# Products of ones on TensorE ahead of and inside the pair loop of latent attention

### What does this kernel compute?

```python
qf = jnp.concatenate([q_nope, q_rope], axis=-1)
kf = jnp.concatenate([k_nope, jnp.broadcast_to(k_rope[:, :, None], (B, S, MLA_HEADS, QK_ROPE))], axis=-1)
...
s = jnp.einsum('bqhd,bkhd->bhqk', qblk, k).astype(jnp.float32) * scale
s = jnp.where(mask[None, None], s, NEG_INF)
p = jax.nn.softmax(s, axis=-1).astype(v.dtype)
return jnp.einsum('bhqk,bkhd->bqhd', p, v)
```

### Which lines change?

Between the waits for the last two query jobs, TensorE now makes 20 products of ones; and at the end of each step m of the pair loop up to m = 9, six more, into the bank of 6 and 7 that this step's value products don't write. From m = 4 on that bank holds the value products of pair m-4, so the six are preceded by a wait for the a_lo of that pair.

```diff
-                    for j in (w + 8, w + 9):
-                        is_read(pe, j)
+                    is_read(pe, w + 8)
+                    keep_busy(job_banks(w + 8)[:, 3, :], 20)
+                    is_read(pe, w + 9)
                     pe.wait_ge(qf_ready, 4 * nth + 4)
                     pe.wait_ge(kr_ready, nth + 1)
                     m0 = HEADS // 2 * nth
+                    heads0 = k.get("oact")
                     for m in range(HEADS // 2 + 3):
...
                             for e in range(2):
                                 head_out(2 * h + e, mvt, mpt[:, 2 * (h % 2) + e, :], (pt_ready, m0 + h + 1), 6)
+                        if m < HEADS // 2 + 2:
+                            if m >= 4:
+                                pe.wait_ge(oact_ready, heads0 + m - 3)
+                            keep_busy(bk[:, 6 + m % 2, :], 6)
                     pe.wait_ge(oact_ready, k.get("oact"))
```

### Where does the old version spend its time?

The page is one execution under the profiler, slowest core; times in us unless marked ns, Lnnn a source line. Parts: engine busy times, 40 slices in busy tenths (PEclk is TensorE's granted clock), DMA queues, the critical chain, the costliest instruction groups (busy, mean ns, idle before and its releaser), DMA issues.

```text
span 2438.7 us, 37573 instructions
## 1 busy us (share of the span) xinstructions
PE 2262.4 (93%) x14486; PEld 2054.7 (84%) x14486; DVE 1635.7 (67%) x1943; ACT 1216.4 (50%) x1898; POOL 366.2 (15%) x513
## 2 busy tenths in 40 slices
PE   2999999999999995999988999998999799998998
PEld 2998977998999894898866998987987798876987
DVE  6677754767776755766875776775766776654654
ACT  2544455544553454544554554535545554565543
POOL 0111100111121003111000120800210221000210
PEclk9999999999999997999977999999999899988999
DMA  8789872878897951798664578512778378441653
GB/s 326 258 287 325 284 256 91 283 266 319 262 320 257 281 189 43 253 316 284 213 240 143 176 265 277 180 35 87 242 288 247 98 255 287 133 131 54 188 198 104
DMA packets 295522, 532.98 MB, mean 219 GB/s; under 512 B 10065, under 2 KB 185564, under 8 KB 295388
## 3 DMA queue, kind: packets, MB, share of 16 engines
q1 hardware_dynamic: 262396, 358.05, 44.8%
q0 software_dynamic: 32992, 173.09, 20.0%
HBM read 530.00 MB, written 1.11 MB: 218 GB/s over the span
## 4 chain that ended last, share of the span: by engine, by line
PE 83%; DVE 7%; ACT 5%; issue 3%; DMA 2%; SPq 0%; POOL 0%; DVEq 0%; ACTq 0%
PE bk L1340 12%; PE bk L1341 12%; PE bk L1342 12%; PE bk L1239 9%; PE bk L1241 9%; PE bk L1240 8%; PE bk L1391 4%; PE bk L1589 2%; PE bk L1284 1%; DVE w_lo L1706 1%; PE bk L1227 1%; PE bk L1229 1%; PE bk L1228 1%; DVE mod_acc L1725 1%; PE bk L1317 1%
## 5 line engine op out<-in xcount | busy, mean ns | idle before, releaser
L1706 DVE TENSOR_TENSOR w_lo<-raw,w_hi 128x1024 fp32r<-128x1024 f32 (+5 forms) x720 | 833.2, 1186 | 520.9 <-ACT w_hi L791 519.3
L791 ACT ACTIVATE w_hi<-raw 128x1024 fp32r<-128x1024 f32 (+5 forms) x720 | 683.0, 976 | 683.0 <-PE bk L1241 335.7
L1340 PE MATMUL bk<-a_hi,w_hi 128*128 128x256 f32 x2332 | 665.0, 285 | 5.2 <-DVE a_lo L1791 5.2
L1341 PE MATMUL bk<-a_lo,w_hi 128*128 128x256 f32 x2332 | 663.5, 285 | 0.0
L1342 PE MATMUL bk<-a_hi,w_lo 128*128 128x256 f32 x2332 | 663.2, 284 | 0.0
L1340 PEld LDWEIGHTS bk<-a_hi,w_hi 128*128 128x128 f32 x2332 | 451.6, 194 | 6.5 <-DVE a_lo L1791 4.0
L1341 PEld LDWEIGHTS bk<-a_lo,w_hi 128*128 128x128 f32 x2332 | 451.6, 194 | 0.0
L1342 PEld LDWEIGHTS bk<-a_hi,w_lo 128*128 128x128 f32 x2332 | 451.4, 194 | 0.0
L1725 DVE SCALAR_TENSOR_TENSOR mod_acc<-mod_raw,cact,mod_acc 128x1536 f32<-128x1536 f32 x182 | 329.9, 1813 | 35.4 <-DMA mod_raw<-in_ada_w 20.4
L1241 PE MATMUL bk<-w_hi,hid_lo 128*128 128x512 f32 x832 | 327.4, 394 | 0.0
L1239 PE MATMUL bk<-w_hi,hid_hi 128*128 128x512 f32 x832 | 324.3, 390 | 3.0 <-DVE w_lo L1706 3.0
(11 more groups left out here) (341 smaller groups left out, 3221.9 us busy)
## 6 DMA issues: line engine op xcount, KB each, us to landing
raw<-in_ffn_w SPq DMA_DIRECT2D x128, 1024.0 KB, 5.8
mod_raw<-in_ada_w POOLq DMA_DIRECT2D x128, 768.0 KB, 6.2
raw<-in_ffn_w_gu SPq DMA_DIRECT2D x88, 1024.0 KB, 7.6
mod_raw<-in_mod_w POOLq DMA_DIRECT2D x80, 768.0 KB, 6.9
raw<-in_ffn_w_down SPq DMA_DIRECT2D x40, 1024.0 KB, 7.1
first_mod<-in_mod_w SPq DMA_DIRECT2D x16, 768.0 KB, 10.0
raw<-in_sb_w_qkv SPq DMA_DIRECT2D x12, 1024.0 KB, 6.6
raw<-in_conv_w_pw SPq DMA_DIRECT2D x12, 1024.0 KB, 5.5
```

Source lines behind the costliest of these rows:

```text
L791: ins = act.activation(o(w_hi[:, p % OPS, :]), r(raw[:, c % RAWS, :]), ACT.Copy)
L1340: pe.matmul(o, wh, a_hi[:, f, :], start=(f == 0), stop=False)
L1341: pe.matmul(o, wh, a_lo[:, f, :], start=False, stop=False)
L1706: ins = dve.tensor_tensor(o(w_lo[:, p % OPS, :]), r(raw[:, c % RAWS, :]), o(w_hi[:, p % OPS, :].bitcast(F32)), ALU.subtract)
```

### What were the times without the change?

| what | value |
|---|---|
| time of the profiled execution | 2440.32 us |
| span of that execution | 2438.7 us |
| TensorE (PE) busy, share of the span | 2262.4 us, 93% |
| VectorE (DVE) busy, share of the span | 1635.7 us, 67% |
| ScalarE (ACT) busy, share of the span | 1216.4 us, 50% |
| first pair loop: first scores, first matmul behind the loop | 1256.13 us, 1318.70 us |
| granted TensorE clock, 1265 to 1295 us | 0.50 |
| second pair loop: first scores, first matmul behind the loop | 2165.92 us, 2218.67 us |
| granted TensorE clock, 2165 to 2175, 2185 to 2205 us | 0.57, 1.00 |
| start of L2013 in two neighbouring pairs of the second loop | 2192.13 us, 2197.58 us |

### What was expected?

The pair loops were taken as bound by a cycle through VectorE and ScalarE, not by matmuls. Losses of 6 and 18 us (24 us) plus 7 us for the clock gave 2476 us, range 2460 to 2502.

### Faster or slower?

Change in run time: +0.83%.

The changed kernel took 2462.78 us (median of 7 runs, 2459.67 to 2469.14), the kernel before 2444.95 us beside it (median of 7, 2436.69 to 2452.28): a ratio of 1.0083, with an interval of 1.0063 to 1.0103. The change costs about 18 us. The profiled execution of the changed kernel took 2465.49 us (span 2463.9 us), 25.2 us more than the profiled one of before.

A forecast was written before the change was run, and what follows sets the result against it.

The forecast's parts named there:

- 24 us at the full clock: Both latent-attention stages: net loss of some 6 us in the first and some 18 us in the second.
- 7 us for a clock that might fall: Pair loops: added for part of the up to 32 us that half speed after TensorE's idles could cost.
- the main term: Pair loops, from the fifth pair: TensorE waits for a_lo before the next scores; about 8.9 us a pair, not 7.19 and 5.45.
- one costs 0.32 us: Price of one new product on TensorE: 0.32 us, so twenty cost 6.4 us and six add 1.9 us.
- what is left of the 6: First latent-attention stage: the 6 us is its forecast loss, net of what the clock gives.
- the drain: Last pairs of each loop: serialized like the three pairs before, about 2.5 us more.
- up to 32 us at stake: Both stages: idles of some 2.8 us may drop the clock; about 12 us a pair at half speed, up to 32 us more.
- Nothing absorbed later: Stages behind the pair loops: bound by TensorE, so they absorb nothing of the loss.
- The other side: Both loops: products fit wholly into idle time, the clock holds, loops run at the VectorE cycle; kernel near 2432 us.

### Why was the prediction right in its mechanism and too high in its sum?

Forecast were 2476 us (2460 to 2502), 31 us more than before: 24 us at the full clock and 7 us for a clock that might fall. Measured were 2462.78 us, 17.8 us more. The parts below are read from the two stretches around the pair loops, from the last query matmul to the first matmul behind the loop, in one profiled execution of each kernel; there the change cost 22.4 us.

**The main cause.** The six products write the bank that still holds the value products of pair m-4, and so wait until VectorE has read them (its instruction a_lo, which ends 4.41 us after the maximum of pair m began). That wait stands in front of the scores of pair m+1, which before ran ahead of it, so the next maximum comes only behind a_lo, products and scores. With the same products in the same place, but in a bank that needs no such wait, the two stretches took 118.3 us together instead of 145.8 us (123.5 us before), and the kernel 0.9968 of before instead of 1.0083. With the wait kept and no product behind it from step 4 on, the second stretch was still 9.8 us longer than before. This is what was forecast as the main term, and it was shown. Three further kernels between before and the change take it apart:

| step from before to the change | stretches, us | medians, us |
|---|---|---|
| twenty products ahead of the loop, nothing else | -12.3 | -12.2 |
| six more in each step, in a bank that needs no wait for the a_lo | +7.2 | +4.6 |
| the six in the bank that must wait, with twelve more products filling the idle ahead of the wait in the steps 4 to 7 | +14.2 | +17.7 |
| that idle left empty, which is the change | +13.3 | +7.8 |
| sum | +22.4 | +17.8 |

**The pair's length.** Forecast were about 8.9 us a pair at the full clock, from the time to the end of the a_lo, six products of 0.32 us and the scores of two heads (these three come to 8.8 us). Measured were 8.55 us, in every pair from the fifth on once the idle was filled and the clock held. What failed in size is the step "one costs 0.32 us": that was the spacing between one score matmul of 128 columns and the next, larger one, and a product of ones takes 0.24 us. Six take 1.44 us (1.54 us behind a wait) and twenty 4.56 us, not 6.4 us, so the first scores of the second stage came 1.8 us later than before and not some 4 us. The same helper was already called in the kernel before, and its rows there show the right price:

```profile
2240.56 3.73 PE L1273 MATMUL bk<-one 128*128 128x128 f32 x32
```

These are sixteen products, two records each.

**The sum at the full clock.** Forecast were 24 us, 6 in the first stage and 18 in the second. With the idle filled, so that the clock was 1.00 throughout, the two stretches lost 9.1 us (-1.2 and +10.3; the medians 10.1 us). By parts, against before:

| part of the stretch | forecast, first and second stage, us | measured, us |
|---|---|---|
| from the last query matmul to the fifth maximum | -1.6 (what is left of the 6) and +2 | -6.0 and +1.0 |
| three pairs, from the fifth to the eighth maximum | +5.1 and +10.4 | +4.1 and +9.3 |
| the drain, from the eighth maximum to the end | +2.5 and +2.5 | +0.7 and 0.0 |

The terms that failed are three. The full clock over the first four pairs gave back 6.0 us in the first stage, and the forecast left only 1.6 us for it. The drain lost 0.7 us in both stages instead of 5 us; its clock rose from 0.65 and 0.67 to 1.00, and what the waits cost there and what the clock gave isn't shown apart. And the terms of the second stage come to 14.9 us, where 18 us were put down. The wrong price of a product accounts for 2.1 us in the pairs and about 1 us at the start.

**The clock.** That idles of some 2.8 us would let the clock fall was forecast, with up to 32 us at stake, and 7 us were added for it. In the steps 4 to 7 of the change the idles were 2.06 to 3.04 us, TensorE went at half speed behind seven of these eight, and the pairs that this touched took 10.1 to 11.8 us (forecast were about 12). It cost 13.3 us in the profiled executions and 7.8 us by the medians; the profiled execution of the change lay 2.7 us above the median of its runs, the one with the idle filled 1.4 us below. So the 7 us were about right by the medians and too low for these executions; why the two measures differ isn't shown.

**How far the range was luck.** With the idle filled the kernel took 2454.92 us, which lies below the range. The sum at the full clock was more than twice too high, and 2462.78 us lies in the range, 2.8 us above its lower end, only with the clock's fall on top.

**Nothing absorbed later.** Of the 25.2 us between the two profiled executions 22.4 us lie in the two stretches and 3.2 us between them, and 0.3 us were gained behind the second: the later stages gave nothing back, as forecast. What made up the 3.2 us stays open.

**The other side.** If the products had only filled idle time with the clock held, about 2432 us were forecast. The kernel with the six in the bank that needs no wait, which held the clock at 1.00 through the scores of both loops, took 2436.8 us: that way was open but for some 5 us, and it was closed by the bank that the six were given. The kernel with the twenty products alone took 2432.2 us, but that it met the number is chance, as it has no six and its clock fell to 0.55 in the first loop.

### What carries over to other kernels?

Filler work on an engine that runs its queue in order needs its operands and its output free at the moment at which it is issued: a wait in front of filler is a wait in front of all that follows, and here a wait that formerly stood behind the next scores moved ahead of them. Give filler a destination that the next real instruction waits for anyway (here the bank of the next scores), and look at where the cycle of the loop closes before asking whether the engine has idle time. Then ask whether the loop needs it at all: the lowest median here is that of the kernel with the twenty products ahead of the loop and none inside it. A higher granted clock is no proof of gain: 0.85 and 0.95 around the two loops instead of 0.66 and 0.87 went with 18 us more.

### What was not expected of the hardware?

- Two idles of the same 3.04 us, one pair apart in the second loop after the change, had different ends: behind the first the six products took 1.54 us to the next start, behind the second 2.86 us. In the kernel that kept the wait and left out the six behind it, scores ran at half speed from the start behind an idle of 1.73 us, but there the clock was at half speed before the idle too.
- The way back differs as much. Before the change TensorE was busy without a gap from 1256.1 us to 1301.8 us in the first loop, and its matmuls went at half speed until about 1299 us (granted clock 0.50 from 1265 to 1295 us); in the second loop they came back to full speed after about 13 us (2166.6 to 2179.9 us). With six products in each step, six products at half speed (from 2211.18 us) were already followed by scores at the full clock (from 2214.63 us). The Trainium skill, "TensorE: Matmul & The Clock Gate", section "HAM oscillation — how this bites in real kernels", describes a loop that waits in each pass and then starts each pass at the lower clock; the trace after the change agrees in kind, with half-speed products behind seven of the twelve waits.
- Work added to fill an idle made the kernel faster: 96 more products, in front of the wait for the a_lo, took it from 1.0083 to 1.0043 of before.
